# A hybrid decoder layer on 8 cores: one unit's parts made during the row of roots, the last down units taken raw

## The chip, the cores and the metric

The kernel runs on all 8 cores of one Trainium2 chip, as one program with the same instructions on each. The time is the device time of the slowest core, in microseconds (us). Before the change it is 395.76 us, the median of three runs (394.89 to 395.87). Each core works on its own 64 of the 512 tokens and reads all weights itself; no core waits for another.

The engines are TensorE (PE in the rows; PEld is its weight load), VectorE (DVE), ScalarE (ACT), GpSimd (POOL) and SyncE (SP), whose queue issues nearly all transfers.

## The reference, cut to what matters

One decoder layer in float32. Four token mixers work side by side on one input projection, are lifted, gated and summed; then comes a gated MLP with a causal convolution of width 3, and a last norm.

```python
def rmsnorm(x, g):
    y = x * lax.rsqrt(jnp.mean(x * x, axis=-1, keepdims=True) + EPS)
    return y * g

def conv_glu_mlp(x, w_up, conv_w, conv_b, w_down):
    h = causal_dwconv(x @ w_up, conv_w) + conv_b
    g, u = jnp.split(h, 2, axis=-1)
    return (jax.nn.silu(g) * u) @ w_down          # 512 x 2816 @ 2816 x 1024

p = rmsnorm(x, mix_norm_g) @ w_in                 # 1024 -> 10256 columns
ya, yb, yc, yd = mlstm(...), short_conv_mixer(...), mamba2_mixer(...), stick_breaking_attention(...)
lifted = einsum('bsie,ied->bsid', stack([ya, yb, yc, yd]), w_lift)
x = x + sum_i(sigmoid(gates_i) * lifted_i) @ w_out
x = x + conv_glu_mlp(rmsnorm(x, ffn_norm_g), w_up, ffn_conv_w, ffn_conv_b, w_down)
return rmsnorm(x, final_norm_g)
```

## The kernel before

All large weights come as a stream of units of 128 x 1024 float32 (512 KB). `ORDER` is the order in which SyncE fetches them, each into a buffer of a ring (`raw` and others) as soon as the buffer is free. A product in float32 with one pass needs operands rounded to the type float32r, so most units are split: ScalarE copies the unit to a rounded high part (`hi_until`, L903), VectorE subtracts that from the raw unit and gets the low part (`lo_until`, L1230), and TensorE multiplies high by high, low by high and high by low. `SPLITS` is the list of these units in order, `hi_until(n)` and `lo_until(n)` make the parts of the first n of them, and both wait: `hi_until` for the unit's transfer and for the buffer of parts, of which there are 5 (for most down units 4 others), `lo_until` for the high part. The units in `WHOLE` are not split: TensorE multiplies them raw, as float32 (`whole_rows`, L536).

**The start.** The window units (`win`, 12 of them) give the convolution channels and the keys of 512 tokens, with the activations of 512 tokens as the moving operand, so each has 24 products of 128 x 512 (`window`, L574). Between them stand the batches: four units of rows or gates for the core's own 66 or 70 tokens, 6 products each (`batch`, L547). TensorE's order is window 0, batch 0, window 1, batch 1, the row of roots, window 2, batch 2, and so on. The first norm's factor for each of the 512 tokens isn't multiplied into the activations but into the results. ScalarE sums the squares of the key tiles and takes the root (L954 and L955), VectorE lays the 512 roots on diagonals (`r_diag`, L1282), TensorE spreads them over all partitions (`key_roots`, the row of roots, L556), and VectorE copies that to `r_win` (L1308) and scales the windows with it (`window_scaled`, L1289). Then come the taps of the convolution (L968 on ScalarE, L1235 on VectorE). The third window unit is number 10 of `SPLITS`.

**The MLP.** It goes in 11 rounds. An up unit set of four gives 2 x 256 columns; its rows are scaled (L1155), turned by TensorE (L799), and get their own tap on ScalarE (`own_taps`, L1164) and the two others on VectorE (`taps`, L1235). Then `silu` (L1169) and the product (`hidden`, L1587) give a tile `h` of 2 x 128 hidden channels by 64 tokens. `hidden_high` (L1173) and `hidden_low` (L1591) split it into `h_parts`, high in columns 0 to 63 and low in columns 64 to 127, so that one product of a down unit's high or low half-width part with `h_parts` gives both at once: the sums of the high half in partitions 0 to 63 of the PSUM bank, those of the low half in 64 to 127. There are two such banks, one for each 512 output columns (`down0`, `down1`), which take all 22 down units (0 to 21), three rounds behind the up units. Each has four products (L858).

**The end.** When all are done, ScalarE copies the low rows of both banks (`x2_lo`, L1204), VectorE adds the high rows (`x2`, L1626), and the last norm follows (L1207 to L1211, L1633) and the store. All semaphores are written out by hand; each engine works through its own list in the order in which the code stands.

Of the kernel before, what the change touches and what calls it, by code (L numbers as in the profile page):

```python
# [132 lines left out]
WHOLE = [u for u in ORDER if u[0] in ("lift", "out") and u[-1] % 2 or u[0] == "up" and u[-1] == 3 or u[0] == "value"]  # L133
# [110 lines left out]
def build(nc, w_stream, w_small, x_win, x_keys, x_own, x_tok, vecs, rows, final, consts, out_tok):  # L244
# [162 lines left out]
    def tiles_of(bank, n, width):  # L407
# [11 lines left out]
        n3_rstd y_made out_stored""".split()  # L419
# [96 lines left out]
    def _(pe):  # L516
# [326 lines left out]
        for t in range(UPS + DOWN_LAG):  # L843
            if 1 <= t < UPS:
                for q in range(4):
                    up(t, q)
                    if q == 1:
                        turn_up(t - 1)
            if t >= DOWN_LAG:
                pe.wait_ge(S["h_split"], t - DOWN_LAG + 1)  # L850
            for u in down_units(t - DOWN_LAG):

                f = u[1]
                high, low = split(u)
                for e in range(2):
                    ps = take(f"down{e}") if f == 0 else ps_of(f"down{e}")
                    for q, w in enumerate((high, low)):
                        ins = pe.matmul(ps[:, :], h_parts[:, f, :], w[:, e * T:e * T + T], start=(f == 0 and q == 0),  # L858
                                        stop=(f == NFF - 1 and q == 1), skip_group_check=True)
                ins.then_inc(S["split_used"], 1)  # L860
                if t == UPS - 1 and f % 2 == 0:
                    turn_up(t)
            if t == DOWN_LAG:

                for e in range(2):
                    pe.matmul(ps_of(f"down{e}")[0:OUT, :], cst[0:OWN, K_IDENT + HALO:K_IDENT + OWN], x1[:, e * T:e * T + T],
                              start=False, stop=False, skip_group_check=True)

    @block.scalar
    def _(act):  # L870
# [84 lines left out]
        act.activation(r_key[:, 1, :], r_key[:, 1, :], ACT.Exp, scale=-0.5).then_inc(S["n1_rstd"], 1)  # L955

# [239 lines left out]
        hi_until(SPLIT_BY[("down", NFF - 2)])  # L1196
        own_taps(UPS - 1)
        hi_until(len(SPLITS))
        silu(UPS - 1)
        hidden_high(UPS - 1)  # L1200
        table(EXP_LN)
        for e in range(2):
            act.wait_ge(S["split_used"], len(USED))
# [10 lines left out]
    def _(dve):  # L1214
# [68 lines left out]
        ins.then_inc(S["n1_diag"], 1)  # L1283

# [330 lines left out]
        lo_until(SPLIT_BY[("down", NFF - 2)])  # L1615
        taps(UPS - 1)
        lo_until(len(SPLITS))
        hidden(UPS - 1)
        hidden_low(UPS - 1)

        dve.wait_ge(S["final_loaded"], 16)
        dve.wait_ge(S["split_used"], len(USED))
        for e in range(2):
            c = slice(e * T, e * T + T)
            dve.wait_ge(S["x2_lo_made"], e + 1)  # L1625
            dve.tensor_tensor(x2[:, c], x2_lo[:, c], ps_of(f"down{e}")[0:OUT, :], ALU.add).then_inc(S["x2_made"], 1)  # L1626
# [120 lines left out]
```

## Time and profile before

| | before |
|---|---|
| median of the runs | 395.76 us |
| the profiled execution, its own time | 397.44 us |
| its span, core 3, the slowest | 395.7 us |
| spans of cores 0 to 7 | 394.5, 389.3, 389.7, 395.7, 392.8, 390.7, 394.9, 394.4 us |
| TensorE busy | 361.2 us (91%) |
| VectorE busy | 265.1 us (67%) |
| ScalarE busy | 250.6 us (63%) |
| moved by transfers | 95.44 MB, 241 GB/s |

The span goes from the first to the last instruction of a core. The profile comes from one execution, and from its slowest core. Busy times of the engines overlap, so they don't sum to the span. The granted clock (PEclk) is TensorE's, as a share of full speed: 1.00 is 2.4 GHz and 0.50 is 1.2 GHz.  In a timeline a row can stand for several instructions (x4), and lengths of neighbours can overlap a little, since the engines are pipelined.

### The profile page before, as it was taken

To read this page: it belongs to the slowest core of one execution; us is meant where nothing else is said; L and a number is where in the kernel's file an instruction comes from. 1 tells how busy PE (TensorE), PEld (TensorE's weight loads), DVE (VectorE), ACT (ScalarE), POOL (GpSimd) and SP (SyncE) were. 2 spreads that over 40 slices of the span, in tenths; PEclk is the share of its full clock that TensorE was granted. 3 is DMA by queue.
4 is the path that set the end of the run, shared out by engine and by line. 5 is a ranking of instruction groups with operands and counts; after the bars stand their busy time and mean duration, and the time that the engine had idled before them with its cause. 6 is when DMAs were issued, how large, how long until landed. Compare 5 with 4: busy or idle time off the path is not lost. (4 is left out here: it accounts for less than half of the span.)

```text
span 395.7 us, 4785 instructions; the slowest of 8 cores (389.3 to 395.7 us)
## 1 busy us (share of the span) xinstructions
PE 361.2 (91%) x1711; PEld 242.4 (61%) x1711; DVE 265.1 (67%) x423; ACT 250.6 (63%) x374; POOL 2.5 (1%) x8
## 2 busy tenths in 40 slices
PE   0899399999989999999999989999999999999952
PEld 0656177766767777677787877744445456565641
DVE  1674598879789656288266330457456999999872
ACT  2667856977896345736576474132359998998852
POOL 1000000000000000000000000000000000000000
PEclk9999779999999999999999999999999999999996
DMA  7999559657537586148993795999779999999601
GB/s 182 299 330 321 206 156 307 190 193 247 169 107 272 205 267 213 55 143 234 297 345 151 207 292 222 291 316 383 283 242 278 327 325 344 327 309 335 249 2 27
DMA packets 26487, 95.44 MB, mean 241 GB/s; under 512 B 3006, under 2 KB 3150, under 8 KB 26464
## 3 DMA queue, kind: packets, MB, share of 16 engines
q1 hardware_dynamic: 26080, 94.39, 73.2%
q0 software_dynamic: 240, 0.61, 0.7%
q8 instruction: 14, 0.23, 0.2%
q10 hardware_dynamic: 144, 0.14, 0.1%
q14 instruction: 9, 0.07, 0.1%
HBM read 94.86 MB, written 0.26 MB: 240 GB/s over the span
## 5 line engine op out<-in xcount | busy, mean ns | idle before, releaser
L1230 DVE TENSOR_TENSOR w_lo<-raw,w_hi 128x1024 fp32r<-128x1024 f32 x83 | 99.1, 1220 | 33.9 <-ACT w_hi L903 33.7
L903 ACT ACTIVATE w_hi<-raw 128x1024 fp32r<-128x1024 f32 x83 | 86.0, 1053 | 35.2 <-PE ps_P L574 15.3
L574 PE MATMUL ps_P<-xn_hi,w_hi 128*128 128x512 f32 x96 | 40.8, 425 | 16.0 <-DVE xn_lo L1258 11.7
L547 PE MATMUL ps_O<-w_hi,xo_hi 128*66 128x512 f32 (+1 forms) x120 | 47.6, 396 | 1.5 <-DVE w_lo L1230 1.5
L547 PE MATMUL ps_O<-w_lo,xo_hi 128*66 128x512 f32 (+1 forms) x120 | 47.2, 393 | 0.0
L547 PE MATMUL ps_O<-w_hi,xo_lo 128*66 128x512 f32 (+1 forms) x120 | 47.1, 392 | 0.0
L574 PE MATMUL ps_P<-xn_hi,w_lo 128*128 128x512 f32 x96 | 39.6, 413 | 0.0
L574 PE MATMUL ps_P<-xn_lo,w_hi 128*128 128x512 f32 x96 | 39.3, 409 | 0.0
L574 PEld LDWEIGHTS ps_P<-xn_hi,w_hi 128*128 128x128 f32 x96 | 19.3, 201 | 21.7 <-issue 17.5
L1230 DVE TENSOR_TENSOR w_lo<-raw_more,w_hi 128x1024 fp32r<-128x1024 f32 x21 | 25.3, 1219 | 6.1 <-ACT w_hi L903 6.0
L547 PE MATMUL ps_P<-w_hi,x_hi 128*66 128x512 f32 x66 | 27.7, 420 | 0.4 <-issue 0.3
L547 PE MATMUL ps_P<-w_lo,x_hi 128*66 128x512 f32 x66 | 26.0, 394 | 0.0
L547 PE MATMUL ps_P<-w_hi,x_lo 128*66 128x512 f32 x66 | 25.9, 393 | 0.0
L547 PEld LDWEIGHTS ps_O<-w_hi,xo_hi 128*66 128x66 f32 (+1 forms) x120 | 16.4, 137 | 12.2 <-DVE w_lo L1230 2.0
L877 ACT ACT_TABLE_LOAD x17 | 21.8, 1283 | 2.9 <-DVE d_w L1481 1.4
L547 PEld LDWEIGHTS ps_O<-w_lo,xo_hi 128*66 128x66 f32 (+1 forms) x120 | 16.4, 137 | 11.2
L547 PEld LDWEIGHTS ps_O<-w_hi,xo_lo 128*66 128x66 f32 (+1 forms) x120 | 16.4, 137 | 10.6
L903 ACT ACTIVATE w_hi<-raw_more 128x1024 fp32r<-128x1024 f32 x21 | 21.8, 1053 | 1.3 <-PE ps_O L547 1.3
L574 PEld LDWEIGHTS ps_P<-xn_lo,w_hi 128*128 128x128 f32 x96 | 19.3, 201 | 4.4
L574 PEld LDWEIGHTS ps_P<-xn_hi,w_lo 128*128 128x128 f32 x96 | 19.3, 201 | 3.8
L1235 DVE SCALAR_TENSOR_TENSOR f_cv<-ps_O,vec,f_cv 128x64 f32<-128x64 f32 x88 | 18.9, 277 | 1.4 <-ACT f_cv L1164 1.0
L858 PE MATMUL ps_M<-down_hi,h_parts 128*128 128x512 f32 x36 | 17.6, 488 | 0.0
(281 smaller groups left out, 600.5 us busy)
## 6 DMA issues: line engine op xcount, KB each, us to landing
raw<-w_stream SPq DMA_DIRECT2D x93, 512.0 KB, 5.9
raw_more<-w_stream SPq DMA_DIRECT2D x50, 512.0 KB, 10.7
raw_late<-w_stream SPq DMA_DIRECT2D x19, 512.0 KB, 9.1
xw<-x_win SPq DMA_DIRECT2D x4, 512.0 KB, 11.0
raw_early<-w_stream SPq DMA_DIRECT2D x4, 512.0 KB, 18.7
keys<-x_keys SPq DMA_DIRECT2D x4, 512.0 KB, 20.1
raw_spare<-w_stream SPq DMA_DIRECT2D x4, 512.0 KB, 12.5
cst<-consts SPq DMA_DIRECT2D x1, 497.5 KB, 16.2
```

The source lines that it names most:

```text
L547: ins = pe.matmul(ps[0:x.shape[-1], :], x[:, k0 + k, :], w[:, c], start=(first and k == 0 and q == 0), stop=(last and k == 1 and q == 2))
L574: ins = pe.matmul(ps[:, :], w[:, c], x[:, k, :], start=(k == 0 and q == 0), stop=(k == KD - 1 and q == 2))
L858: ins = pe.matmul(ps[:, :], h_parts[:, f, :], w[:, e * T:e * T + T], start=(f == 0 and q == 0), stop=(f == NFF - 1 and q == 1), skip_group ...
L877: act.preload_act_table_set(name)
L903: act.activation(parts_of(u)[0], place, ACT.Copy).then_inc(S["hi_made"], 1)
L1230: dve.tensor_tensor(parts_of(u)[1], raw_of(u)[0], parts_of(u)[0].bitcast(F32), ALU.subtract)\
L1235: return dve.scalar_tensor_tensor(out=out, in0=x, scalar=w, in1=out, op0=ALU.mult, op1=ALU.add)
```

## The change

It has two edits. The first: unit 10 of `SPLITS`, the third window unit, gets its high part on ScalarE right after the root's Exp, ahead of the table load and the gate of the first batch (`hi_until(11)`), and its low part on VectorE right after `r_diag`, ahead of `r_win` (`lo_until(11)`).

The second: down units 20 and 21, those of the last round, are in `WHOLE`. TensorE multiplies them raw in float32 with the unsplit `h`, 64 columns held and 512 moving, the first half of the output columns for both units and then the second half. A semaphore `down_done` counts the halves. `x2_lo` waits only for unit 19, and VectorE's addition for its own half. The last `hidden_high` and `hidden_low` are gone.

```diff
-WHOLE = [u for u in ORDER if u[0] in ("lift", "out") and u[-1] % 2 or u[0] == "up" and u[-1] == 3 or u[0] == "value"]
+WHOLE = [u for u in ORDER if u[0] in ("lift", "out") and u[-1] % 2 or u[0] == "up" and u[-1] == 3 or u[0] == "down" and u[1] >= NFF - 2 or u[0] == "value"]
...
+            if t - DOWN_LAG == UPS - 1:
+                break
             if t >= DOWN_LAG:
                 pe.wait_ge(S["h_split"], t - DOWN_LAG + 1)
             for u in down_units(t - DOWN_LAG):
...
+        pe.wait_ge(S["h_made"], UPS)
+        pair = [arrived(u) for u in down_units(UPS - 1)]
+        for e in range(2):
+            for n, w in enumerate(pair):
+                ins = pe.matmul(ps_of(f"down{e}")[0:OUT, :], h[:, (UPS - 1) % 2, n, :], w[:, e * T:e * T + T], start=False,
+                                stop=(n == 1), skip_group_check=True)
+            ins.then_inc(S["down_done"], 1)
...
         act.activation(r_key[:, 1, :], r_key[:, 1, :], ACT.Exp, scale=-0.5).then_inc(S["n1_rstd"], 1)
+        hi_until(11)
...
-        hi_until(SPLIT_BY[("down", NFF - 2)])
         own_taps(UPS - 1)
-        hi_until(len(SPLITS))
         silu(UPS - 1)
-        hidden_high(UPS - 1)
         table(EXP_LN)
         for e in range(2):
-            act.wait_ge(S["split_used"], len(USED))
+            act.wait_ge(S["split_used"], USED[("down", NFF - 3)])
...
         ins.then_inc(S["n1_diag"], 1)
+        lo_until(11)
...
-        lo_until(SPLIT_BY[("down", NFF - 2)])
         taps(UPS - 1)
-        lo_until(len(SPLITS))
         hidden(UPS - 1)
-        hidden_low(UPS - 1)
 
         dve.wait_ge(S["final_loaded"], 16)
-        dve.wait_ge(S["split_used"], len(USED))
         for e in range(2):
             c = slice(e * T, e * T + T)
             dve.wait_ge(S["x2_lo_made"], e + 1)
+            dve.wait_ge(S["down_done"], e + 1)
             dve.tensor_tensor(x2[:, c], x2_lo[:, c], ps_of(f"down{e}")[0:OUT, :], ALU.add).then_inc(S["x2_made"], 1)
```

On VectorE around the row of roots, before (`w_lo` is the low part, `vr` a scaled window, `xs` a tap):

```order
L1282 TENSOR_SCALAR r_diag<-cst,r_key 128x128 [waits cst_loaded,n1_rstd]
L1282 TENSOR_SCALAR r_diag<-cst,r_key 128x128 x3
L1308 COPY r_win<-ps_M 128x512 [waits n1_sum]
L1289 TENSOR_TENSOR vr<-ps_P,r_win 128x512 [waits split_used,M3_read]
L1289 TENSOR_TENSOR vr<-ps_P,r_win 128x512 [waits split_used]
L1230 TENSOR_TENSOR w_lo<-raw,w_hi 128x1024 [waits hi_made]
L1235 SCALAR_TENSOR_TENSOR xs<-vr,vec,xs 128x511 [waits conv_tap]
```

And with the change:

```order
L1291 TENSOR_SCALAR r_diag<-cst,r_key 128x128 [waits cst_loaded,n1_rstd]
L1291 TENSOR_SCALAR r_diag<-cst,r_key 128x128 x3
L1239 TENSOR_TENSOR w_lo<-raw,w_hi 128x1024 [waits hi_made]
L1318 COPY r_win<-ps_M 128x512 [waits n1_sum]
L1299 TENSOR_TENSOR vr<-ps_P,r_win 128x512 [waits split_used,M3_read]
L1299 TENSOR_TENSOR vr<-ps_P,r_win 128x512 [waits split_used]
L1244 SCALAR_TENSOR_TENSOR xs<-vr,vec,xs 128x511 [waits conv_tap]
```

The subtraction moved from behind the two scaled windows to ahead of `r_win`. On ScalarE the copy `w_hi<-raw` that waits for `raw1` likewise went from behind `gate` to ahead of the table load.

On ScalarE in the tail, before, from the last but one silu on:

```order
L1169 ACTIVATE f_si<-f_cv 128x128 [waits f_conv]
L1173 ACTIVATE h_parts<-h 128x2x64 [waits h_made]
L903 ACTIVATE w_hi<-raw_more 128x1024 [waits split_used,raw6]
L1164 ACTIVATE f_cv<-ps_O,vec 128x64 [waits h_made,up_turned]
L1164 ACTIVATE f_cv<-ps_O,vec 128x64 x3
L903 ACTIVATE w_hi<-raw_late 128x1024 [waits split_used,raw21]
L1169 ACTIVATE f_si<-f_cv 128x128 [waits f_conv]
L1173 ACTIVATE h_parts<-h 128x2x64 [waits h_made]
L877 ACT_TABLE_LOAD
L1204 ACTIVATE x_lo<-ps_M 64x512 [waits split_used] x2
```

And with the change:

```order
L1181 ACTIVATE f_si<-f_cv 128x128 [waits f_conv]
L1185 ACTIVATE h_parts<-h 128x2x64 [waits h_made]
L1176 ACTIVATE f_cv<-ps_O,vec 128x64 [waits h_made,up_turned]
L1176 ACTIVATE f_cv<-ps_O,vec 128x64 x3
L1181 ACTIVATE f_si<-f_cv 128x128 [waits f_conv]
L888 ACT_TABLE_LOAD
L1213 ACTIVATE x_lo<-ps_M 64x512 [waits split_used] x2
```

Two copies to `w_hi` and the one to `h_parts` are gone between the silu and the table load, behind which `x_lo` follows in both.

On TensorE in the tail, before: unit 19's products and the last round's:

```order
L858 MATMUL ps_M<-w_hi,h_parts 128x512 [waits lo_made]
L858 MATMUL ps_M<-w_lo,h_parts 128x512
L858 MATMUL ps_M<-w_hi,h_parts 128x512
L858 MATMUL ps_M<-w_lo,h_parts 128x512
L858 MATMUL ps_M<-w_hi,h_parts 128x512 [waits lo_made,h_split]
L858 MATMUL ps_M<-w_lo,h_parts 128x512
L858 MATMUL ps_M<-w_hi,h_parts 128x512
L858 MATMUL ps_M<-w_lo,h_parts 128x512
L858 MATMUL ps_M<-w_hi,h_parts 128x512 [waits lo_made]
L858 MATMUL ps_M<-w_lo,h_parts 128x512
L858 MATMUL ps_M<-w_hi,h_parts 128x512
L858 MATMUL ps_M<-w_lo,h_parts 128x512
```

And with the change:

```order
L860 MATMUL ps_M<-w_hi,h_parts 128x512 [waits lo_made]
L860 MATMUL ps_M<-w_lo,h_parts 128x512
L860 MATMUL ps_M<-w_hi,h_parts 128x512
L860 MATMUL ps_M<-w_lo,h_parts 128x512
L876 MATMUL ps_M<-raw_more,h 64x512 [waits raw21,raw6,h_made]
L876 MATMUL ps_M<-raw_late,h 64x512
L876 MATMUL ps_M<-raw_more,h 64x512
L876 MATMUL ps_M<-raw_late,h 64x512
```

Eight products with 128 columns held, each unit's first behind its low part, became four with 64 held, behind the two transfers and `h`.

## Rows read from the trace of the kernel before

**Rows 1.** Waits of TensorE, whole span: total us, times, longest us.
```profile
PE ps_P L574 <- DVE w_lo L1230: 4.3, 2, 3.3
PE ps_M L858 <- DVE h_parts L1591: 4.3, 2, 3.5
```

**Rows 2.** Timeline round the row of roots: start us, length us, engine, what, [idle before].
```profile
41.94 0.21 ACT L955 ACTIVATE r_key<-r_key 128x4 f32<-128x4 f32 x1
...
43.20 1.39 PE L556 MATMUL ps_M<-r_diag,cst 128*128 128x512 f32 x2 [3.01 <-DVE r_diag L1282]
...
44.05 1.04 ACT L903 ACTIVATE w_hi<-raw 128x1024 fp32r<-128x1024 f32 x1
44.63 0.69 DVE L1308 COPY r_win<-ps_M 128x512 f32<-128x512 f32 x1 [1.57 <-PE ps_M L556]
...
46.08 1.52 ACT L968 ACTIVATE xs<-vr,vec 128x512 f32<-128x512 f32 x2 [0.99 <-DVE vr L1289]
46.56 1.21 DVE L1230 TENSOR_TENSOR w_lo<-raw,w_hi 128x1024 fp32r<-128x1024 f32 x1
...
47.69 4.55 DVE L1235 SCALAR_TENSOR_TENSOR xs<-vr,vec,xs 128x511 f32<-128x511 f32 x6
...
47.92 0.77 PE L574 MATMUL ps_P<-xn_hi,w_hi 128*128 128x512 f32 x1 [3.33 <-DVE w_lo L1230]
```

**Rows 3.** Source view of L499, SyncE's queue, at 22.6 us: the third window unit's transfer.
```profile
L499 SPq DMA_DIRECT2D raw<-w_stream x1: 870/870/870, 22.6 to 22.6; - x1
...
DMA to landing us min/median/max: 19.0/19.0/19.0
```

**Rows 4.** Timeline, 52 to 57 us: the second batch's low parts, and its first product.
```profile
52.16 4.63 DVE L1230 TENSOR_TENSOR w_lo<-raw,w_hi 128x1024 fp32r<-128x1024 f32 x4
...
56.39 0.39 PE L547 MATMUL ps_O<-w_hi,xo_hi 128*66 128x512 f32 x1
```

**Rows 5.** Waits of ScalarE, 50 to 100 us.
```profile
ACT w_hi L903 <- PE ps_P L574: 8.5, 3, 4.7
```

**Rows 6.** Timeline, 100 to 112 us: the one later wait of this stretch.
```profile
100.11 0.67 ACT L1060 ACTIVATE rest_bc<-ps_M 128x264 f32<-128x264 f32 x2 [1.13 <-PE ps_M L694]
...
111.65 0.45 PE L547 MATMUL ps_O<-w_hi,xo_hi 128*66 128x512 f32 x1 [1.50 <-DVE w_lo L1230]
```

**Rows 7.** Timeline of the tail, from 378 us on.
```profile
378.57 1.04 ACT L903 ACTIVATE w_hi<-raw_more 128x1024 fp32r<-128x1024 f32 x1
...
379.04 0.50 PE L858 MATMUL ps_M<-w_hi,h_parts 128*128 128x512 f32 x1 [0.79 <-DVE h_parts L1591]
...
379.52 1.28 ACT L1164 ACTIVATE f_cv<-ps_O,vec 128x64 f32<-128x64 f32 x4
...
380.83 1.76 DVE L1235 SCALAR_TENSOR_TENSOR f_cv<-ps_O,vec,f_cv 128x64 f32<-128x64 f32 x8
382.24 0.31 ACT L1169 ACTIVATE f_si<-f_cv 128x128 f32<-128x128 f32 x1 [0.49 <-DVE f_cv L1235]
382.51 1.22 DVE L1230 TENSOR_TENSOR w_lo<-raw_late,w_hi 128x1024 fp32r<-128x1024 f32 x1
383.64 0.28 DVE L1587 TENSOR_TENSOR h<-f_cv,f_si 128x128 f32<-128x128 f32 x1
...
384.65 0.50 PE L858 MATMUL ps_M<-w_hi,h_parts 128*128 128x512 f32 x1 [3.47 <-DVE h_parts L1591]
...
388.74 1.28 DVE L1626 TENSOR_TENSOR x<-x_lo,ps_M 64x512 f32<-64x512 f32 x2 [4.14 <-ACT x_lo L1204]
```

**Rows 8.** Timeline at 372 us: two raw float32 products, 66 columns held.
```profile
372.24 1.88 PE L536 MATMUL ps_P<-raw_late,x_whole 128*66 128x512 f32 x4
```

**Rows 9.** Busy time by stretch, core 3: us, busy (count) of each engine, PEclk.
```profile
48.00:54.00 6.00, 6.00 (x14) 4.68 (x15) 5.86 (x8) 3.96 (x5) 0.00 (x0) 0.50 0.28 87
379.00:381.50 2.50, 2.13 (x8) 1.43 (x8) 1.86 (x5) 2.50 (x6) 0.00 (x0) 1.00 0.00 0
386.00:388.00 2.00, 1.98 (x5) 0.99 (x3) 0.00 (x0) 0.00 (x0) 0.00 (x0) 0.50 0.00 0
```

More of the change, by code:

```diff
@@ L418, in build @@
         x1_hi_made up_turned f_tap f_conv f_silu h_made h_hi_made h_split x2_lo_made x2_made n3_sq n3_sum
-        n3_rstd y_made out_stored""".split()
+        n3_rstd down_done y_made out_stored""".split()
     S = {n: ctx.enter_context(nc.semaphore(n)) for n in names}
@@ L858, in _ @@
                         ins = pe.matmul(ps[:, :], h_parts[:, f, :], w[:, e * T:e * T + T], start=(f == 0 and q == 0),
-                                        stop=(f == NFF - 1 and q == 1), skip_group_check=True)
+                                        stop=False, skip_group_check=True)
                 ins.then_inc(S["split_used"], 1)
```

## Prediction

> **What bounds the kernel now.** I read the page's busy shares first. TensorE is busy for 91% of the span, the other engines for less than 70%, so in most of the run a gain elsewhere buys nothing. The list of TensorE's waits comes next, because it names the few places where the others hold it up. Past the start-up two stand out [rows 1]: 3.3 us ahead of the third window unit and 3.5 us ahead of the last down products, each the longest of its line's two. A third of 3.0, ahead of the row of roots [rows 2], stays. The change has one edit at each of the first two.
>
> The timeline round the roots shows how the second wait comes about [rows 2]. The root's Exp ends at 42.15, the row of roots runs from 43.20 to 44.59, and then TensorE is idle until 47.92. Window unit 2 (the third) needs its low part, and that ends at 47.77, because VectorE makes it after r_win and two scaled windows. ScalarE makes its high part at 44.05, after a table load and a gate. Nothing in the unit depends on any of these. The timeline of the tail shows a chain through three engines [rows 7]: own taps on ScalarE at 379.52, taps on VectorE at 380.83, silu at 382.24, the low part of down unit 21 from 382.51 to about 383.7, the hidden product at 383.64, its own high and low parts, and TensorE at 384.65, after 3.47 us of idleness.
>
> **The front edit.** ScalarE's copy (1.04) now follows the Exp: 42.17 to 43.21. VectorE's subtraction (1.21) follows it and the diagonal: 43.24 to 44.45. The unit must have landed. Its transfer was issued at 22.64 and took 19.0 [rows 3], so it was there at 41.64, half a microsecond ahead. The row of roots itself keeps its time, so window unit 2 can start at 44.6 instead of 47.92, which is 3.3 earlier.
>
> What is queued behind the two new waits? On ScalarE, the table load and the gate of the first batch slip by about 1.05, to end near 45.2, and ScalarE then waits for the scaled windows until 46.08 anyway, so that costs nothing. On VectorE, r_win waited for the roots until 44.63 and is now reached at 44.45: also nothing. The removal of the subtraction between the scaled windows and the conv taps lets these start at 46.85 (first activation of xs at 46.08, half of 1.52) instead of 47.69, 0.84 earlier.
>
> Next TensorE wants the second batch's parts. VectorE makes the four of them after the taps, from 52.16, in 4.63, or 1.16 each [rows 4]: the first is ready at 53.3 and TensorE came for it at 56.39, because the window's 24 products took 8.5. Fourteen of them ran in the 6.0 us from 48 to 54 at a granted clock of 0.50 [rows 9], 0.43 each, the level of 1.2 GHz; the other ten took 2.4, at 2.4 GHz. After the change the first low part is ready at 53.3 − 0.84 = 52.5. The window ends at 44.6 + 5.6 = 50.2 if all 24 run at 0.235, at 53.1 if the slow stretch is as long as before, and at 44.6 + 10.3 = 54.9 if all are slow. The engine was idle for 3.0 and 3.3 us around a short piece of work before the slow stretch; only the first of these gaps is left, so I take the middle case or better. The second batch then starts between 52.5 and 53.1: 3.3 to 3.9 earlier, 1.5 if the whole window is slow. I take 3.8 for this core, since VectorE decides.
>
> Is the gain kept? VectorE and ScalarE are only 0.84 earlier at this point and have to catch up. They can: between 50 and 100 us ScalarE stood still for 8.5 us for window units to be used up [rows 5], waits that start from TensorE and so end earlier by TensorE's gain. The one later place where TensorE is held up is at 111.65, by 1.50 [rows 6], at the end of a chain that begins when ScalarE gets the spread sums at 100.11, for which it waited 1.13 on TensorE. That chain moves with TensorE by up to the whole gain, and at worst by 0.84 + 1.13 = 2.0. From there to 378 the waits sum to little, so what is gained is shifted to the end. SyncE's transfers are issued when buffers come free, so they move too. I take 3.8, with 0.84 and 3.9 as ends.
>
> **The tail edit.** It removes for down units 20 and 21 two high parts on ScalarE (1.04 each), two low parts on VectorE (1.22 each), the split of the last hidden tile, and eight rounded products; it adds four raw ones. ScalarE's chain: the high part of unit 20 stood at 378.57, right ahead of the own taps at 379.52. These now take its place, 0.93 earlier with a hand-over [rows 7]. VectorE follows: taps from 379.9 to 381.65, silu from 381.3 to 381.6. The low part of unit 21 no longer stands ahead of the hidden product, so that (0.28) ends at 381.95 instead of 383.92, and the raw products need nothing else: the transfers had landed, since ScalarE had copied from both before its silu. They start at 382.0 instead of 384.65: 2.65 earlier.
>
> The price of a raw product is that of the up stage's [rows 8]: two of 512 columns took 1.88, in four records. Four are twice that, 3.76, less the drain at the end, which is in it twice (0.16, by the 0.39 that a rounded product is long in rows 4, against the 0.235 from one to the next): 3.6, or 0.43 from record to record. The eight rounded ones took 3.3, from 384.65 to 387.98. So the product time is nearly a tie, but only because the old ones ran slowly: the granted clock is 0.50 from 386 to 388 [rows 9], after the 3.47 us of idleness. The idleness began at 384.65 − 3.47 = 381.18, so the new gap is 382.0 − 381.2 = 0.8, as long as the 0.79 ahead of the round before [rows 7], in which the granted clock was 1.00 [rows 9]. I take full clock, 3.6; at 1.2 GHz it would be 7.0.
>
> The Trainium skill (FP8 and Floating Point Precision, section on TensorE precision notes) says that true FP32 takes four passes through the array. This trace agrees, 0.86 for a raw product against 0.235 for a rounded one. By the rule alone the edit doubles TensorE's work, sixteen passes for eight; that speaks against it.
>
> After the products: before, both halves waited for all eight, then x_lo (0.60) and the two additions, which ended at 388.74 + 1.28 = 390.02. Now x_lo needs only unit 19's products, done at 381.2, and follows silu and a table load by 384.2; the first addition runs during the second half's products. The last product ends at 385.6, and one addition (0.64) follows: 386.3. From there on nothing differs. Gain: 390.02 − 386.27 = 3.75. Below, 0.3 if the products are slow; above, 4.3 if they overlap better than the up stage's.
>
> ScalarE reads partitions 64 to 127 of the bank while TensorE adds into 0 to 63, an overlap that the trace of before doesn't have. I take no cost. If it held the products up until x_lo is done (384.2), the end would be 2.2 later, still 1.5 ahead. The Trainium skill (PSUM — Partial Sum Buffer, PSUM bank collisions raise a hardware error) lets two engines use different quadrants of one bank at once; by it the cost is nothing too.
>
> **Sum.** For this core 395.7 − 3.8 − 3.75 = 388.2. The slowest of eight decides, and core 6 ended only 0.8 before this one and core 0 1.2 before; the core with the longest stall gains most, so I take 7.1 for the slowest, not 7.55: a span of 388.6. The profiled execution took 397.44, so 390.3; the median of the runs shown is 395.76, so **388.7**.
>
> **Rivals.**
> *VectorE keeps the front gain at 0.84.* For it: its taps and four low parts are back to back from 47.69 to 56.8. Against it: ScalarE's 8.5 us of waits. Time: 395.76 − 0.84 − 3.75 = 391.2.
> *The raw products run at 1.2 GHz.* For it: the clock fell in this very place. Against it: the gap shrinks from 3.47 to 0.8. Time: 388.7 + 3.4 = 392.1.
> *Both gain in full on the slowest core, and the second batch's earlier start lets later slow stretches go*: 395.76 − 3.9 − 4.3 = 387.6, and less if there is more.
> *Slower: the new wait for the landing stops ScalarE and VectorE.* The unit lands behind four tiles of keys. r_win now starts 2.3 after the landing (1.04, 1.21 and two hand-overs), or at 44.63. Each microsecond beyond a landing of 42.3 costs one. The taps have 0.84 in hand and the tail 3.75, so slower than before needs a landing after 46.9, 5.3 later than in rows 3. At 48.5 the time would be 397.4. Little speaks for it.
> *The edit doesn't do what it says*: the window would start at 47.9 still. The order of instructions excludes this, except through the wait for the landing; with the tail's gain alone the time would be 395.76 − 3.75 = 392.0.
>
> **How the numbers follow.** Forecast 0.66, VectorE 0.15, half clock 0.10, more than forecast 0.05, slower 0.03, and 0.01 for no difference. The range takes the forecast's own spread (the whole front gain and tail gain, 387.0, to the window all slow, 391.0) and the first rival: 386.9 to 391.8. Only the half clock and the slower case lie outside, with a part of the fourth. A measurement of this kernel tells 0.3% from no change, 1.2 us; all cases but the last two are beyond that: faster 0.96, same 0.01, slower 0.03.
>
> **What would show it.** Right: on TensorE, a window product directly behind the roots, with no 3.3 us wait; the second batch near 52.5 to 53.1; in the tail a gap under 1 us, four raw products in about 3.6 at a granted clock of 1.00, and the end of the span some 6.3 us after the last of them. Wrong: the wait ahead of the second batch over 2 us with a TensorE wait near 108 that has grown by as much as was gained; raw products of 0.85 per record; ScalarE waiting for a transfer ahead of window unit 2's copy.

## The result and the profile after

Four executions of the changed kernel took 389.52 to 417.45 us, median 391.87; four of the kernel before took 394.65 to 395.87, median 395.32. The 417.45 is a slow execution, in which four of the cores had a lower granted clock (0.88 to 0.95), and the comparison leaves it out; the median of the other three is 391.65. The ratio is 0.9894, with a 95% interval of 0.9845 to 0.9943: 4.2 us faster, between 2.3 and 6.1. The same two edits timed a second time, beside the experiments below, gave 0.9869 (0.984 to 0.9897), which is 5.2 us. The forecast was 388.7, 7.1 us faster, in a range of 386.9 to 391.8. The direction is right and the size is too large by 2 to 3 us. By the time alone the 391.65 is nearer to three of the rivals (391.2, 392.0 and 392.1) than to the forecast, so the trace has to tell what happened.

The profiled execution took 392.09 against the forecast 390.3 for it, and 397.44 before. Its slowest core is 3 again, with a span of 390.3 where 395.7 was before. TensorE is busy for 93% of it, against 91%.

The waits of TensorE in core 3 answer to [rows 1] (engine, what it worked on, the line, what it waited for: total us, times, longest us). L574 is a window product, L876 a raw down product, L860 a rounded one, L547 a product of a batch. (The second batch is batch 2 of the order above, the first one behind the row of roots.)

```profile
PE ps_O L547 <- DVE w_lo L1239: 2.8, 2, 2.3
PE ps_P L574 <- DVE vr L1299: 1.5, 1, 1.5
...
PE ps_M L876 <- DVE h L1597: 0.9, 1, 0.9
PE ps_M L860 <- DVE h_parts L1601: 0.6, 1, 0.6
```

Both long waits are gone. Two others stand out. The window unit waits 1.5 for `vr`, a scaled window, which the forecast did not have. And the wait that was 1.5 long at 111.65 [rows 6] is 2.3.

The timeline round the row of roots answers to [rows 2] and [rows 4] (start us, length us, engine, line, what, [idle before and what ended it]):

```profile
41.34 0.21 ACT L966 ACTIVATE r_key<-r_key 128x4 f32<-128x4 f32 x1
41.45 1.04 ACT L914 ACTIVATE w_hi<-raw 128x1024 fp32r<-128x1024 f32 x1
...
42.52 1.23 DVE L1239 TENSOR_TENSOR w_lo<-raw,w_hi 128x1024 fp32r<-128x1024 f32 x1
...
42.60 1.10 PE L556 MATMUL ps_M<-r_diag,cst 128*128 128x512 f32 x2 [1.08 <-DVE r_diag L1291]
43.74 0.69 DVE L1318 COPY r_win<-ps_M 128x512 f32<-128x512 f32 x1
...
44.46 1.29 DVE L1299 TENSOR_TENSOR vr<-ps_P,r_win 128x512 f32<-128x512 f32 x2
...
45.21 0.61 PE L574 MATMUL ps_P<-xn_hi,w_hi 128*128 128x512 f32 x1 [1.51 <-DVE vr L1299]
...
46.04 4.55 DVE L1244 SCALAR_TENSOR_TENSOR xs<-vr,vec,xs 128x511 f32<-128x511 f32 x6 [0.29 <-ACT xs L980]
...
50.51 4.62 DVE L1239 TENSOR_TENSOR w_lo<-raw,w_hi 128x1024 fp32r<-128x1024 f32 x4
...
52.39 0.39 PE L547 MATMUL ps_O<-w_hi,xo_hi 128*66 128x512 f32 x1
```

The high part follows the Exp at once, the low part is ready at 43.75, and `r_win` starts at 43.74 behind it. Yet the window's first product stands at 45.21, when the first of the two scaled windows (0.65 each) is done.

The timeline of the tail answers to [rows 7]:

```profile
376.74 1.28 ACT L1176 ACTIVATE f_cv<-ps_O,vec 128x64 f32<-128x64 f32 x4
...
377.22 0.50 PE L860 MATMUL ps_M<-w_hi,h_parts 128*128 128x512 f32 x1 [0.55 <-DVE h_parts L1601]
...
378.05 1.75 DVE L1244 SCALAR_TENSOR_TENSOR f_cv<-ps_O,vec,f_cv 128x64 f32<-128x64 f32 x8 [0.89 <-ACT f_cv L1176]
...
379.46 0.31 ACT L1181 ACTIVATE f_si<-f_cv 128x128 f32<-128x128 f32 x1 [1.44 <-DVE f_cv L1244]
...
379.90 0.29 DVE L1597 TENSOR_TENSOR h<-f_cv,f_si 128x128 f32<-128x128 f32 x1
...
380.25 1.07 PE L876 MATMUL ps_M<-raw_more,h 128*64 128x512 f32 x2 [0.90 <-DVE h L1597]
...
381.08 1.08 ACT L1213 ACTIVATE x_lo<-ps_M 64x512 f32<-64x512 f32 x2
381.15 1.02 PE L876 MATMUL ps_M<-raw_late,h 128*64 128x512 f32 x2
...
382.01 1.02 PE L876 MATMUL ps_M<-raw_more,h 128*64 128x512 f32 x2
...
382.31 0.68 DVE L1633 TENSOR_TENSOR x<-x_lo,ps_M 64x512 f32<-64x512 f32 x1 [2.12 <-PE ps_M L876]
...
382.87 1.02 PE L876 MATMUL ps_M<-raw_late,h 128*64 128x512 f32 x2
...
384.00 0.68 DVE L1633 TENSOR_TENSOR x<-x_lo,ps_M 64x512 f32<-64x512 f32 x1 [1.01 <-PE ps_M L876]
```

Busy time by stretch, core 3 (us, busy and count of PE, PEld, DVE, ACT, POOL, then the granted clock, the DMA share and GB/s), answers to [rows 9]:

```profile
46.00:48.00 2.00, 2.00 (x6) 1.57 (x5) 1.89 (x3) 2.00 (x4) 0.00 (x0) 0.50 0.26 102
48.00:50.00 2.00, 2.00 (x8) 1.59 (x8) 1.93 (x4) 2.00 (x3) 0.00 (x0) 0.78 0.01 2
...
380.25:384.00 3.75, 3.64 (x8) 1.01 (x8) 0.68 (x1) 2.62 (x5) 0.00 (x0) 1.00 0.00 0
```

The raw products ran at a granted clock of 1.00, where the old ones had 0.50.

**Where the 5.4 us of this core went.** Four points of the run split the span: the row of roots, the second batch's first product, unit 18's first down product (the L858/L860 line in the two tails above and in [rows 7]), and the end of the second addition.
- The row of roots is at 42.60 instead of 43.20. That 0.6 comes from the loads ahead of it, and no edit touches these.
- From the roots to the second batch: 9.79 instead of 13.19. So 3.4 is gained.
- From there to unit 18: 324.83 instead of 322.65. So 2.2 is given back, and 1.2 kept.
- From unit 18 to the end of the second addition: 7.46 instead of 10.98. So 3.5 is gained, and the 5.6 behind it is as before.

0.6 + 1.2 + 3.5 is 5.3. The tail did what was forecast for it. The front was gained nearly as forecast in this one core, and then mostly lost again.

### The profile page after: what moved, and what is told of

The parts are those of the page before. It is cut to its first block and busy times, and to the rows that moved or that the text cites. A ratio compares the mean times of both kernels' runs of the same rounds, so it can differ in the third digit from the quotient of the medians.

```text
span 390.3 us, 4778 instructions; the slowest of 8 cores (383.8 to 390.3 us)
## 1 busy us (share of the span) xinstructions
PE 361.9 (93%) x1711; PEld 241.9 (62%) x1711; DVE 262.6 (67%) x420; ACT 247.9 (64%) x371; POOL 2.5 (1%) x8
## 5 line engine op out<-in xcount | busy, mean ns | idle before, releaser
L574 PE MATMUL ps_P<-xn_hi,w_hi 128*128 128x512 f32 x96 | 40.3, 419 | 15.2 <-DVE xn_lo L1267 12.7
L547 PE MATMUL ps_O<-w_hi,xo_hi 128*66 128x512 f32 (+1 forms) x120 | 47.6, 397 | 2.8 <-DVE w_lo L1239 2.8
L547 PE MATMUL ps_O<-w_lo,xo_hi 128*66 128x512 f32 (+1 forms) x120 | 47.4, 395 | 0.0
L547 PE MATMUL ps_O<-w_hi,xo_lo 128*66 128x512 f32 (+1 forms) x120 | 47.2, 393 | 0.0
L574 PE MATMUL ps_P<-xn_hi,w_lo 128*128 128x512 f32 x96 | 39.1, 408 | 0.0
L574 PE MATMUL ps_P<-xn_lo,w_hi 128*128 128x512 f32 x96 | 39.1, 407 | 0.0
L574 PEld LDWEIGHTS ps_P<-xn_hi,w_hi 128*128 128x128 f32 x96 | 19.1, 199 | 20.5 <-issue 14.1
L547 PE MATMUL ps_P<-w_hi,x_hi 128*66 128x512 f32 x66 | 27.7, 420 | 0.4 <-issue 0.3
L1239 DVE TENSOR_TENSOR w_lo<-raw_more,w_hi 128x1024 fp32r<-128x1024 f32 x20 | 24.1, 1217 | 5.5 <-ACT w_hi L914 5.4
L547 PE MATMUL ps_P<-w_lo,x_hi 128*66 128x512 f32 x66 | 26.0, 394 | 0.0
L547 PE MATMUL ps_P<-w_hi,x_lo 128*66 128x512 f32 x66 | 25.9, 393 | 0.0
L547 PEld LDWEIGHTS ps_O<-w_hi,xo_hi 128*66 128x66 f32 (+1 forms) x120 | 16.4, 137 | 13.9 <-DVE w_lo L1239 3.8
L547 PEld LDWEIGHTS ps_O<-w_lo,xo_hi 128*66 128x66 f32 (+1 forms) x120 | 16.4, 137 | 11.2
L547 PEld LDWEIGHTS ps_O<-w_hi,xo_lo 128*66 128x66 f32 (+1 forms) x120 | 16.4, 137 | 10.5
L574 PEld LDWEIGHTS ps_P<-xn_lo,w_hi 128*128 128x128 f32 x96 | 19.0, 198 | 4.3
L914 ACT ACTIVATE w_hi<-raw_more 128x1024 fp32r<-128x1024 f32 x20 | 20.8, 1053 | 1.3 <-PE ps_O L547 1.3
L574 PEld LDWEIGHTS ps_P<-xn_hi,w_lo 128*128 128x128 f32 x96 | 19.0, 198 | 3.7
L860 PE MATMUL ps_M<-down_hi,h_parts 128*128 128x512 f32 x36 | 17.6, 488 | 0.0
```

The costliest lines, as they stand in the source:

```text
L547: ins = pe.matmul(ps[0:x.shape[-1], :], x[:, k0 + k, :], w[:, c], start=(first and k == 0 and q == 0), stop=(last and k == 1 and q == 2))
L574: ins = pe.matmul(ps[:, :], w[:, c], x[:, k, :], start=(k == 0 and q == 0), stop=(k == KD - 1 and q == 2))
L914: act.activation(parts_of(u)[0], place, ACT.Copy).then_inc(S["hi_made"], 1)
L1239: dve.tensor_tensor(parts_of(u)[1], raw_of(u)[0], parts_of(u)[0].bitcast(F32), ALU.subtract)\
```

## The experiments

Each kernel was read with the same points, in all eight cores. That matters because the slowest core changes from run to run: the spans of the cores of one execution differ by 3 to 6.5 us.

**Both edits again, and each edit alone.** `e0_both` is the changed kernel. `e1_front_only` is the kernel before with the two lines

```diff
+        hi_until(11)
...
+        lo_until(11)
```

and `e2_tail_only` has all the other lines of the change without these two.

> Both edits once more, so that the single edits beside it can be compared on one chip. From the trace of after: 1.0 to 1.5% faster than before, about 391. Theory (the two edits each bring some 2 and 3.5 us, and the slowest core loses a part of the first behind late transfers): about 4.5 to 5.5 us. Rival (the first edit brings nothing for the slowest core): 3.5 us.

> Only the first edit: the third window unit's parts during the row of roots; the tail as before. Theory: window unit 2 starts 1.5 us behind the row of roots and not 3.3, because its PSUM bank P0 is held until the first scaled window has read it; the second batch starts some 10.0 us after the start of the roots and not 12.1, and the time falls by 1.5 to 2.1 us. Rival (VectorE and the transfers hold it up): the second batch gains, but the time falls by 0.84 or less.

> Only the second edit: the last round's down units raw; the front as before. Theory: from the last rounded round's start (unit 18) to the second addition's end 7.5 us in place of 11.0, at a granted clock of 1.00, and the time falls by 3.5 us. Rival (the clock falls during the raw products in some cores, and the slowest decides): raw records of 0.85 us in at least one core, 1 to 2 us gained.

Measured: both 0.9869 (0.984 to 0.9897), front only 0.995 (0.9933 to 0.9967), tail only 0.9909 (0.9878 to 0.9941). With 395.67 before, that is 5.2, 2.0 and 3.6 us. The two edits add up within what this can tell: 5.6 against 5.2. The tail is worth nearly its 3.75 and the front half of its 3.8.

Over the eight cores the mean distance from the roots to the second batch is 12.1 before, 12.0 with the tail edit alone, 9.8 with the front edit alone and 10.0 in the changed kernel. Core 3, from which the forecast took its 13.19, had the longest of the eight; the others had 11.35 to 12.52. The mean distance from roots to unit 18 fell from 334.3 to 332.3. In one execution of each kernel it is 333.7 to 334.3 with the old front and 331.9 to 332.8 with the new one. So the typical core gains some 2.1 at the front and keeps 1.7 to 2.0.

**What does the window unit wait for?** It writes PSUM bank P0, which window 0 holds until VectorE has read it into `vr`. `e3_bank` gives window unit 2 another bank, M2, and changes nothing else.

```diff
-        plan[f"P{s % 2}"].append(f"win{s}")
+        plan["M2" if s == 2 else f"P{s % 2}"].append(f"win{s}")
```

> Both edits, and window unit 2 goes to the PSUM bank M2, which is free at that time, instead of P0. Theory (the bank is what holds window unit 2): it starts within 0.1 us behind the row of roots, 1.5 us earlier; the second batch is then bound by VectorE's low parts at some 9.1 us after the roots' start, or by the window at half clock, 0.7 to 1.5 earlier than with both edits. The time falls by up to 0.9 us more where nothing else binds. Rival (the wait is one for the low part or the row's own end): no change of the start.

Its timeline, core 3:

```profile
41.58 1.10 PE L556 MATMUL ps_M<-r_diag,cst 128*128 128x512 f32 x2 [1.45 <-DVE r_diag L1291]
41.83 1.23 DVE L1239 TENSOR_TENSOR w_lo<-raw,w_hi 128x1024 fp32r<-128x1024 f32 x1 [0.39 <-ACT w_hi L914]
...
43.11 0.69 PE L574 MATMUL ps_M<-xn_hi,w_hi 128*128 128x512 f32 x1 [0.43 <-DVE w_lo L1239]
```

The unit now waits only for its low part, and starts 1.53 after the roots instead of 2.61 (1.21 in five cores; in core 3 the high part had waited 0.21 for its transfer). So it was the bank that held it. The second batch stands 9.27 to 9.52 after the roots in every core, and 9.27, reached in five, is what VectorE's low part allows. That is where the forecast had put it (52.5 − 43.2 = 9.3). But the time is 0.9878 (0.9848 to 0.9909), no better than both edits. The window now ends before VectorE is ready, so TensorE stands idle ahead of the second batch, for 2.2 to 2.3 us in the five cores whose window ran at full clock, and 0.6 to 0.7 in the other three: VectorE decides in all eight. Core 0, the wait, and in a second view the granted clock just behind it, 0.57 over 4 us:

```profile
48.70 0.41 PE L547 MATMUL ps_O<-w_hi,xo_hi 128*66 128x512 f32 x1 [2.32 <-DVE w_lo L1239]
```

```profile
50.00:54.00 4.00, 4.00 (x13) 2.12 (x12) 4.00 (x5) 1.41 (x2) 0.00 (x0) 0.57 0.89 250
```

In cores 0, 6 and 7 the clock falls like this, and their spread sums end 54.4 to 54.6 after the roots, 1.5 later than the other five's 53.0 to 53.2. In the changed kernel no core's clock falls between the second batch and the spread sums. So VectorE bounds the second batch once the bank does not, and the idle time that then stands ahead of it is paid a second time by the clock in three cores of eight.

**Do transfers keep the gain from lasting?** Between 50 and 70 us, where ScalarE waited for window units before [rows 5], core 3 of the changed kernel shows this (waits of ScalarE, 50 to 75 us):

```profile
ACT w_hi L914 <- DMA raw<-w_stream: 4.4, 2, 3.1
ACT xs L980 <- DVE vr L1299: 3.2, 2, 2.1
ACT w_hi L914 <- PE ps_P L574: 1.6, 1, 1.6
```

The same view of the kernel before:

```profile
ACT w_hi L903 <- PE ps_P L574: 5.9, 2, 4.7
ACT w_hi L903 <- DMA raw<-w_stream: 2.2, 2, 1.7
```

The wait for TensorE has shrunk from 5.9 to 1.6, and that for the weight stream has doubled, from 2.2 to 4.4. The doubling is core 3's alone: over the eight cores the waits for the stream sum to 1.6 on average before (0.2 to 3.7) and 1.7 after (0.2 to 4.4). So the edit doesn't make transfers later as a rule; it takes away the slack in front of them. `e4_ring` lets the early buffers serve a second time for every unit ahead of window unit 4, so that these transfers need no buffer that VectorE frees late.

```diff
-        return n < SPARE_TO if r < EARLY_0 else n < EARLY_TO and last[r][1] == 0
+        return n < SPARE_TO if r < EARLY_0 else n < EARLY_TO and last[r][1] == 0 or n < UNIT[("win", 4)]
```

> Both edits, and the four early raw buffers, which are used once before, are used a second time for units ahead of window unit 4, so that the transfers of batch 2 and 3 run up to nine ahead instead of five. Theory (behind batch 2 the slowest cores lose 1 to 2 us because transfers wait for VectorE's low parts to free the five raw buffers): ScalarE's waits for transfers between 50 and 70 us fall from some 4 us to under 1, and from the spread sums to the turning of the conv channels every core takes 13.0 us, not up to 14.8. The second batch doesn't start earlier. The slowest core gains up to 1.5 us over both edits alone. Rival (that chain of ScalarE and VectorE is long by itself): 14 us and more in some cores as before, no gain.

Measured: 388.92 against 394.89, ratio 0.9844 (0.9817 to 0.9871). The same view of its core 3 has no DMA in it, and no other core's has:

```profile
ACT xs L980 <- DVE vr L1299: 4.8, 2, 3.7
...
ACT w_hi L914 <- PE ps_P L574: 0.7, 1, 0.7
```

What this does to the later wait is seen from the end of the spread sums to the turning of the conv channels (L703). This stretch takes 12.98 to 13.03 in all eight cores of the kernel before, of `e1`, of `e2` and of `e4`. In the changed kernel it takes 14.07 in core 3 and 13.67 in core 7; in `e0_both`, 14.76 in core 0, 13.82 in core 2 and 14.5 in core 7. The TensorE waits in it are 2.04 to 2.27 instead of 1.5, and behind the wait the clock falls as well in cores 0 and 7 of `e0_both`, for 2 to 2.8 us of the stretch (in two others only for its last 0.1 to 0.6). Core 3 of the changed kernel:

```profile
109.21 0.45 PE L547 MATMUL ps_O<-w_hi,xo_hi 128*66 128x512 f32 x1 [2.27 <-DVE w_lo L1239]
```

In these five cores ScalarE's waits for the stream sum to 2.8 to 4.4. The only other such stretch, 13.8 in core 6 of `e6_halves_last` below, has 3.9; in the other 42 cores that have the new front and the old ring they sum to 2.7 at most. With the old front 3.7, in core 7 of the kernel before, cost nothing. So in none to three cores of eight a late transfer now reaches TensorE, and 0.7 to 1.8 us is given back. The median of `e4_ring` is 1 us below that of both edits. The intervals overlap, and `e1` and `e3_bank` have no such stretch without the new ring, so the run shows that the waits for the stream go, but doesn't settle what that is worth.

**The chain behind that wait.** `e8_chain` makes one more weight part on ScalarE ahead of the SiLU table load, and its low part on VectorE ahead of the wait for the spread sums.

```diff
+                hi_until(made[0] + 1)
                 table(SILU)
...
+                lo_until(made[0] + 1)
                 dve.wait_ge(*read("spread_rest0"))
```

> Both edits, and batch 6's last unit gets its high part ahead of ScalarE's two table loads and exponentials behind the spread sums, and its low part on VectorE ahead of the subtraction for ec. Theory (in cores whose clock stays up there TensorE waits 1.5 to 2.3 us for that part near 105 us, which takes back a part of the front edit's gain): the wait goes, and these cores take 11.5 to 12 us from the spread sums to the turning instead of 13.0 to 14.8; a core whose clock falls there stays at 13.0. The slowest core gains 0.5 to 1.5 us. Rival: TensorE waits for the next thing in the same chain (the silu of xs), and nothing is gained.

Measured: 389.1 against 394.89, ratio 0.9832 (0.9799 to 0.9864). The wait falls from about 1.5 to 0.7 and is now ahead of a later unit (core 3):

```profile
107.99 0.47 PE L574 MATMUL ps_P<-xn_hi,w_hi 128*128 128x512 f32 x1 [0.67 <-DVE w_lo L1240]
```

The stretch takes 11.3 instead of 13.0 in five cores and 12.9 in cores 1, 2 and 5, which have no such wait. In those three the granted clock falls instead, as in core 1:

```profile
94.00:96.00 2.00, 2.00 (x7) 1.49 (x7) 2.00 (x4) 1.74 (x4) 0.00 (x0) 0.68 0.59 135
96.00:98.00 2.00, 2.00 (x6) 1.60 (x5) 1.97 (x4) 1.99 (x2) 0.00 (x0) 0.50 1.10 363
```

So the longer chain had hidden a cost of the clock, which comes out where the chain is shorter. The last section has more on it.

**Do the additions sum?** `e9_all` has bank, ring and chain together, and `e10_ring_chain` ring and chain.

> Both edits with all three additions: window unit 2 in bank M2, the early raw buffers used twice, batch 6's last unit's parts ahead of the exponentials. Theory (each takes away a wait behind the front edit that the others leave): second batch at 9.3 us after the roots' start in every core, no wait for transfers over 1 us from 50 to 70, 11.5 us from the spread sums to the turning where the clock stays up. Some 2 to 2.5 us faster than both edits alone, a ratio to the kernel before of 0.979 to 0.982. Rival (what is gained ahead of 110 us is lost again later, since transfers or the slowest core's own later waits decide): 0.983 to 0.985, as with one addition.

> The same without the change of bank. Theory (VectorE decides the second batch's start in half of the cores already, and the bank costs the others 0.5 to 1.5 us): 0 to 0.7 us slower than with the bank. Rival (the bank's gain is swallowed by the low parts behind the taps): the same time.

Measured: 389.04 against 395.11, ratio 0.9838 (0.9814 to 0.9861), and 389.61, ratio 0.986 (0.983 to 0.9889). Neither is below the ring or the chain alone. For all three together 0.979 to 0.982 was expected; what came is the rival's 0.983 to 0.985. All four of these kernels lie 1.4 to 1.7% below the kernel before, and by the time no two of them can be told apart, nor can they be told for certain from both edits alone.

The spans of all eight cores, which stand beside each time, tell more. This is the gain over the kernel before in the same comparison, in us: once for the slowest core, and once for the mean of the eight, each averaged over the executions behind the ratios. The standard error of the second is 0.1 to 0.3, that of the first 0.3 to 0.5.

| kernel | slowest core | mean of the cores |
|---|---|---|
| front only | 2.0 | 2.1 |
| tail only | 3.4 | 3.4 |
| both edits (`e0_both`) | 5.3 | 5.2 |
| and bank | 5.1 | 5.2 |
| and ring | 6.0 | 5.4 |
| and chain | 6.6 | 6.7 |
| and ring and chain | 5.6 | 6.1 |
| and all three | 6.4 | 6.4 |

By the mean, the chain is worth 1.4 us on top of both edits, the ring 0.2 and the bank nothing, and neither adds to the chain. The profiled executions agree. From the row of roots to the turning the mean of the cores is 68.8 us before, 66.5 to 67.6 in the four kernels with the front edit and none of the additions, 66.6 with the bank, 66.6 with the ring, and 65.5 to 65.6 in all three kernels that have the chain. The ring can help only a core with a long wait for the stream, and the profiled execution of the chain alone has none over 1.6. The 0.7 that the bank brings at the second batch is given back by the clock, in three cores of `e9_all` as in three of `e3_bank`.

**The order of the raw products.** `e6_halves_last` goes unit by unit instead of half by half, so both halves are ready only with the last product.

```diff
-        for e in range(2):
-            for n, w in enumerate(pair):
+        for n, w in enumerate(pair):
+            for e in range(2):
...
-            ins.then_inc(S["down_done"], 1)
+        ins.then_inc(S["down_done"], 2)
```

> Both edits, but the four raw products go unit by unit and the semaphore comes after the last one, so both additions wait for all of them, as before the change. Theory (the first half's addition is hidden beside the second half's products): from the start of unit 18's products to the end of the second addition 8.1 us in every core instead of 7.46, which is one addition of 0.65 more. Rival (the additions are not on the path): 7.46.

Core 3, in the tail:

```profile
376.02 1.93 PE L876 MATMUL ps_M<-raw_more,h 128*64 128x512 f32 x4 [0.90 <-DVE h L1597]
376.85 1.08 ACT L1213 ACTIVATE x_lo<-ps_M 64x512 f32<-64x512 f32 x2
377.79 1.88 PE L876 MATMUL ps_M<-raw_late,h 128*64 128x512 f32 x4
...
379.80 1.28 DVE L1633 TENSOR_TENSOR x<-x_lo,ps_M 64x512 f32<-64x512 f32 x2 [3.84 <-PE ps_M L876]
```

The products take as long. The two additions (1.28) now both stand behind them. From unit 18 to the end of the second is 8.09 to 8.10 in the cores, against 7.46. So the order by halves hides one addition, worth 0.63. (This kernel was timed once, 389.93, which cannot show 0.6.)

**How much of the tail's gain is the clock?** `e7_before_warm` is the kernel before with 14 products of 512 columns added behind unit 19's. They write a bank that is free by then and nobody reads them. They fill TensorE's idle time ahead of the last round.

```diff
+                if f == NFF - 3:
+                    for _ in range(14):
+                        pe.matmul(ps_of(f"up{UPS - 2}")[:, :], h_parts[:, 0, :], h_parts[:, 0:4, :], start=True, stop=True,
+                                  skip_group_check=True)
```

> The kernel before, with 14 products of 512 columns more on TensorE behind unit 19, whose results nobody reads; they fill the gap ahead of the last round. Theory (the old tail's eight rounded products were slow by the granted clock alone): the clock stays at 1.00, the eight products take 1.9 us instead of 3.3 to 3.8, and from the start of unit 18's products to the end of the second addition it is 9.6 us in every core instead of 10.2 to 11.4. The time falls by 1.3 to 1.7 us. So of the tail edit's 3.5 us the clock would be worth 1.5 by itself. Rival (the raw products owe nothing to the clock; the old ones were bound elsewhere): no change, 11 us.

Measured: 393.3 against 394.89, ratio 0.9956 (0.9935 to 0.9977), 1.7 us faster. Its core 3:

```profile
377.45 3.35 PE L865 MATMUL ps_P<-h_parts 128*128 128x512 f32 x14
...
381.08 0.50 PE L858 MATMUL ps_M<-w_hi,h_parts 128*128 128x512 f32 x1 [0.28 <-DVE h_parts L1595]
```

and the stretch with its eight last products:

```profile
381.00:383.00 2.00, 1.92 (x8) 1.43 (x8) 0.03 (x1) 1.00 (x1) 0.00 (x0) 1.00 0.00 0
```

The eight products take 2.1 (381.08 to 383.20) instead of 3.3, at a granted clock of 1.00. From unit 18 to the end of the second addition it is 9.75 to 9.77 in every core, against 10.17 to 11.41 before. The 1.7 of the timing has an interval of 0.9 to 2.6, and the mean of the cores fell by 1.2, so both agree with this. Of the 3.5 that the tail edit gives, some 1.2 is thus the stop of the clock's fall, and 2.3 (9.76 − 7.46) the shorter chain. The Trainium skill (TensorE: Matmul & The Clock Gate, section on HAM oscillation) describes bursts of products with waits between them, in which the clock falls and each burst starts at the lower rate, and advises keeping the engine busy. This trace agrees on the fall: 0.50 behind 3.47 us of idleness, 1.00 with the idle time filled. It differs on the start: in core 3 before, the granted clock was still 1.00 from 384.6 to 385.2, for the first products of the burst, and 0.50 from there to 388.6.

## Why the forecast was right in direction and too large

**The tail: right.** Own taps took the place of the high part: they start 0.48 ahead of unit 18's first product, and before 0.48 behind it, 0.96 earlier (forecast 0.93). From that product on, `h` ends 2.97 later (380.19 − 377.22), and before 4.88 later (383.92 − 379.04), so 1.9 sooner, and without the split behind it. The raw products start 3.03 after unit 18's instead of 5.61; forecast 2.65 earlier, measured 2.58. Their gap is 0.90 (forecast 0.8), and their clock 1.00. From the first to the end of the last they take 380.25 to 383.89, 3.64 (forecast 3.6). The first addition lies beside the second half, as `e6` shows. The gain is 3.52 in this core against 3.75. ScalarE's read of partitions 64 to 127, from 381.08 to 382.16, falls among the raw products, and these stay 0.86 apart (381.15, 382.01, 382.87) as they are behind it. This was costed at nothing, and cost nothing. The rival at half clock did not occur in any core of any of the profiled executions.

**The front: the start of the window, missed.** The step that failed is "Nothing in the unit depends on any of these", with its result, a start at 44.6 (1.4 after the roots). The products of window unit 2 read nothing that `r_win` or the scaled windows make, but they write the bank that the first scaled window reads. The wait was in the program all the time, hidden behind the longer one for `w_lo`. The start is 2.61 after the roots (2.66 to 3.55 in three cores), and 1.21 with another bank (`e3_bank`). In [rows 2] it could have been read: the product's destination is `ps_P`, and `vr<-ps_P` stands ahead of it.

**The front: the second batch, in part.** VectorE was to decide, 9.3 after the roots. It decides in one core of the changed kernel (9.28, core 7) and in all eight of `e3_bank` (9.27 to 9.52). In the others of the changed kernel the late window does, at 9.79 to 10.63, in core 3 with part of it at a clock of 0.50 and 0.78 (rows above). Its window took 7.2, between the 5.6 and the 8.5 of the forecast's first two cases, and began 1.2 late. That the sum, 9.8, meets the 9.9 of the middle case is luck: the bank's delay and the shorter slow stretch nearly cancel.

**The front: the size for the slowest core, mis-sized.** The 3.8 was read from core 3, whose second batch was the latest of the eight, 13.19 behind its roots against a mean of 12.1. Its granted clock was 0.50 until 54.1, while that of the seven others was back at 1.00 between 47.9 and 52.0. "The core with the longest stall gains most" is true, and core 3 gained 3.4 up to the second batch. But in the next execution another core, or this one for another reason, is the slowest. What counted over eight cores was the mean gain: 12.1 − 10.0 = 2.1 in the traces, and 2.0 measured by `e1_front_only`. In the table above the slowest core gains as much as the mean for both edits and for each alone, within 0.1.

**"Is the gain kept?": nearly in the typical core, not in the slowest.** ScalarE's 8.5 of waits did give the room that the forecast counted on. What it left out is that the raw buffers are freed by VectorE's low parts, so that the stream comes at VectorE's pace. The rival that VectorE holds the gain at 0.84 came true in part: core 3 kept 1.2 of 3.4, nearer to the rival's 0.84 than to the forecast's 3.8. Of its 2.2, 0.8 went ahead of the spread sums, where 0.6 is one wait that begins with ScalarE's wait for a transfer; 1.0 went in the wait at 109.21; and 0.4 later. `e4_ring` has neither in any core.

**The new wait for the landing: no cost in core 3, a small one in some cores.** In core 3 the copy of unit 10 starts 0.1 before the Exp's row ends, in the profile's rows, and waited for no transfer. In core 4 of the same execution it did:

```profile
39.26 1.06 ACT L914 ACTIVATE w_hi<-raw 128x1024 fp32r<-128x1024 f32 x1 [0.33 <-DMA raw<-w_stream]
```

There the window starts 2.98 after the roots. In core 3 of `e0_both` this wait was 0.72, and in core 2 of `e4_ring` 0.44. So the landing, half a microsecond ahead in [rows 3], is not ahead in every core. The wait was costed at nothing; it delays the window by up to 0.8, in one core of each of these three executions.

**Sum.** Forecast 3.8 + 3.75, less 0.45 for the other cores, 7.1. Measured singly 2.0 + 3.6, together 5.2 in one comparison and 4.2 in the other. Almost all of the error is in the front term. Two points of the range don't follow from the working: the best case named, 3.9 + 4.3, gives 387.6 and not 387.0, and the fifth rival, at 392.0, lies outside too, though the text counts it inside.

**What stays open.** From the turning of the conv channels to unit 18 a core takes 264 to 267 us. No edit here touches that. The mean of the cores is 264.8 to 265.6 in every kernel, so nothing is lost there on the whole, but the cores differ by more than the edits of `e3`, `e4` and `e8` are worth, and that blurs the time of the slowest. What makes them differ was not settled. The sizes in the traces rest on one profiled execution of each kernel.

## What to carry to other kernels

Before a wait is costed as gone, list everything the waiting instruction needs, its output's bank among it: a row's destination names the buffer whose last reader must be done, and a shorter wait can hide behind the longer one. When independent cores have stalls of different lengths, take a gain from the mean over the cores, unless the same core is the slowest in every execution. An idle time on TensorE can cost twice, once for itself and once for the clock behind it, so a chain through other engines ahead of few products is worth shortening even where that adds passes on TensorE.

## What was unexpected in the hardware

**The clock fell without an idle engine.** In the kernel before, core 0, by stretch:

```profile
98.00:100.00 2.00, 2.00 (x9) 1.43 (x8) 2.00 (x3) 0.86 (x3) 0.00 (x0) 0.96 0.59 164
100.00:102.00 2.00, 2.00 (x6) 1.55 (x5) 2.00 (x4) 1.97 (x3) 0.00 (x0) 0.50 0.88 277
102.00:104.00 2.00, 2.00 (x7) 1.60 (x7) 1.97 (x3) 1.97 (x4) 0.00 (x0) 0.68 0.95 289
```

TensorE is busy all the time, and the granted clock is 0.50, the 1.2 GHz level, from 100 to 102. What the engine did just before, from 97.4 on, are products with 4 rows of contraction and then the spread sums, with 12 rows:

```profile
98.66 0.82 PE L694 MATMUL ps_M<-rest,cst 12*128 12x264 f32 x3
```

Whether these are the cause was not tried; core 3 ran the same products without a fall. In this kernel seven cores have such a fall between the spread sums and the turning, and no wait for VectorE there; core 3 has no fall, and waits 1.5 at 111.65. In the changed kernel five cores have the fall and cores 3, 4 and 7 the wait; in `e4_ring` it is four and four. Either way the stretch takes 13.0 us (but for the late transfers above). So the wait at 111.65 [rows 6] was not time that a faster TensorE could have: VectorE's chain sets the end, and a fallen clock was hidden beside it. Only where `e8_chain` shortened the chain did the clock begin to decide, in three cores of eight.

**The granted clock stood a gap of 0.9 us in the tail and not one of 3.5.** With the tail edit, in its order by halves, the tail after unit 18 took 7.45 to 7.47 us in every core and kernel whose records show it, the same to 0.02, while before it differed by 1.2 between cores. With the filler of `e7_before_warm` it was 9.75 to 9.77 in all of them. The scatter of the tail was thus the clock's.

**A gap of 2.3 us did it sometimes.** In `e3_bank` five cores waited 2.2 to 2.3 us at the same place. In three of them the granted clock fell behind it, and in cores 1 and 5 it stayed at 1.00. In `e9_all` all eight waited 2.2 to 2.4 us there, and it fell in three.
